# One encoder layer on eight cores: transposed input load, a second Fourier fold moved ahead of attention, token-block merge and norm, token-major down projection

### What does this kernel compute?

```python
def reference(x, ...):                       # x: (16, 2048, 1024), DEPTH = 1
    proj = x @ w_in                          # q, k, v: 24 heads x 64; u_f: 512; two gates: 1024 each
    for g, (window, dilation) in enumerate(((128, 1), (512, 4), (2048, 16))):
        o[g], lse[g] = dilated_window_attention(q, k, v of 8 heads, T5 bias, window, dilation)
    attn   = sum(softmax(lse over g) * o)                       # 512 wide
    y_four = real(fft2(u_f as 4 groups of 128, axes=(tokens, channels), "ortho")) @ w_fourier_out
    merged = sigmoid(gate_a) * (attn @ w_attn_out) + sigmoid(gate_f) * y_four
    h  = layer_norm(2**0.25 * x + merged @ w_out) * g1 + b1
    ff = square(relu(h @ w_up + b_up)) @ w_down + b_down        # 4096 hidden
    return layer_norm(2**0.25 * h + ff) * g2 + b2
```

### What does the change do?

The host also passes x with channels first (`xt`), which is loaded with a cast to bf16; for the second sequence this is issued during the MLP of the first. The Fourier branch now comes before attention and folds mirrored tokens twice, so that its tables are a quarter as long, in even and odd frequencies. In attention the two heads of a pair are worked on together. Gates are computed as tanh, all for the first 512 tokens partly inside the last attention step, then merge, output projection and first norm go by blocks of 512 tokens. The normalised rows are turned round in bf16, and the rows for the residual are written to DRAM and read back. The down projection takes hidden tokens as the stationary operand, so that its result has tokens first. The diff, cut to its core (`...` marks what is left out):

```diff
+    def load_x(s, tq):
+        dma("pool", xT[:, :, tq * 512:(tq + 1) * 512], xt_d[s, tq], writes=[xT_r[tq]])
...
-            for tt in range(16):
-                xs_ring.need(tt)
-                b = tt % 3
-                for half in range(2):
-                    bk, br = next_bank()
-                    for j in range(4):
-                        dc = half * 4 + j
-                        tr(bk[:, j * 128:(j + 1) * 128], xs[:, b, dc * 128:(dc + 1) * 128], [xs_r[b]], [br])
...
+            for tq in range(4):
+                drain(proj_steps(0, None, [tq]))
+                drain(v_steps(0, range(4 * tq, 4 * tq + 4), None))
+                if tq == 0:
+                    wv_ring.need(0)
+                drain(v_steps(1, [4 * r + tq for r in range(4)], "act", False))
...
+        def fold(c):
+            b = c % 2
+            lo = 1 if c == 0 else 0
+            n0 = 128 * c
+            xa = xT[:, :, n0 + lo:n0 + 128]
+            xar = xT[:, :, S - n0 - lo:S - n0 - 128:-1]
+            xb = xT[:, :, H - n0 - lo:H - n0 - 128:-1]
+            xbr = xT[:, :, H + n0 + lo:H + n0 + 128]
+            for q, (u, v, op) in enumerate(((xa, xar, ALU.add), (xa, xar, ALU.subtract),
+                                            (xb, xbr, ALU.add), (xb, xbr, ALU.subtract))):
+                tt("dve", lev1[:, q, :, lo:128], u, v, op, xT_r, [lev1_r[q]])
...
+            for q, (u, v, op) in enumerate(((0, 2, ALU.add), (0, 2, ALU.subtract),
+                                            (1, 3, ALU.subtract), (1, 3, ALU.add))):
+                tt("dve", lev2[:, b, q], lev1[:, u], lev1[:, v], op, [lev1_r[u], lev1_r[v]], [lev2_r[b * 4 + q]])
...
+        for e_ in range(2):
+            pb = [next_bank() for _ in range(3)]
+            for c in range(4):
+                for m in range(3):
+                    a, z = msl[m]
+                    mm(pb[m][0][0:z - a, :], AB[:, c * 4 + e_, a:z], dft[:, e_, c, :], c == 0,
+                       c == 3 and e_ == 1, [AB_r[c * 4 + e_], dft_r[e_]], [pb[m][1]])
...
+            def emit_qk(i):
+                sb[i] = [next_bank(), next_bank()]
+                for vi, (c, q0, w, bi, bcol) in enumerate(items[i]):
+                    for e2 in range(2):
+                        bk, br = sb[i][e2]
+                        b0 = 64 * e2
+                        mm(bk[:, bcol:bcol + w], qkv[b0:b0 + 64, 1, c * 128:(c + 1) * 128],
+                           qkv[b0:b0 + 64, 0, q0:q0 + w], vi == 0, False, qkr, [br], skip=True)
...
+        drain(gate_steps(range(5, 8)))
+        norm_rec()
+        for part in range(8):
+            norm_mul(3, part)
...
+                tt("pool", row, row, ln_v["ab1"], ALU.add, row_r + ln_v["ab1_r"], row_r)
+                dma("pool", row_s[tt_ * 128:(tt_ + 1) * 128, :], row, reads=row_r, writes=[row_sr[tt_]])
...
+                if not last_seq and fg == 6:
+                    load_x(s + 1, tq)
...
-                for fc in range(32):
-                    mm(bk[:, :], wdn[:, db, fc, :], hidT[:, fc, :], fc == 0, fc == 31, hidT_r + [wdn_r[db]], [br])
...
+                    for sub in range(4):
+                        for j in range(8):
+                            k = kc * 8 + j
+                            mm(bks[sub][0][:, :], hid[:, k, sub * 128:(sub + 1) * 128], wdn[wb_][:, j, :],
+                               k == 0, k == 31, [hid_r[k], wdn_r[wb_]], [bks[sub][1]])
```

More of the change, by code:

```diff
@@ L13 @@
 S = 2048
+H = S // 2
 D = 1024
 NSEQ = 2
-DFF = 4096
 ALPHA = 2.0 ** 0.25
@@ L122, in run @@
             for o in self.ops[e]:
+                need = {}
                 for d in o.deps:
[L124 to L127, removed]
+                    key = ("d", d.sem) if d.dma else ("e", d.eng)
+                    if need.get(key, 0) < d.val:
+                        need[key] = d.val
+                for key, val in need.items():
                     if waited.get(key, 0) >= val:
@@ L198, in reuse, with place @@
-    def reuse(self, name, start, nbytes, nres=1):
-        inherit = []
+    def place(self, name, start, nbytes, nres=1):
+        nbytes = (nbytes + 31) // 32 * 32
+        end = start + nbytes
+        assert start % 32 == 0 and end <= POOL_BYTES, (name, start, end)
+        inherit = {}
+        keep = []
         for reg in self.regions:
-            if reg[0] < start + nbytes and start < reg[1]:
-                reg[3] = False
+            if reg[0] < end and start < reg[1]:
                 for r in reg[2]:
-                    inherit += r.writers + r.readers + r.inherit
-        rs = [Res("%s_%d" % (name, i), inherit) for i in range(nres)]
-        self.regions.append([start, start + nbytes, rs, True])
-        return rs
@@ L209, in add_late @@
[L209 to L213, removed]
+                    r.dead = True
+                    for o in r.writers + r.readers + r.inherit:
+                        inherit[o.idx] = o
+                if start <= reg[0] and reg[1] <= end:
+                    continue
+            keep.append(reg)
+        self.regions = keep
+        rs = [Res("%s_%d" % (name, i), list(inherit.values())) for i in range(nres)]
@@ new lines, in build @@
+    cur = SeqIn(0)
+    cur.place_wv()
+    cur.wqk_ring.load(0, 0)
+    cur.wqk_ring.nxt = 1
+    load_x(0, 0)
+    cur.wv_ring.load(0, 0)
+    cur.wv_ring.nxt = 1
+    load_x(0, 1)
+    cur.wv_ring.need(0)
+    load_x(0, 2)
+    load_x(0, 3)
+    dma("sp", identb, identb_d, writes=identb_r)
+    dma("sp", ccsc, ccsc_d, writes=ccsc_r)
+    dma("sp", alt, alt_d, writes=alt_r)
+    dma("sp", bup, bup_d, writes=bup_r)
+    dma("sp", c512, c512_d, writes=c512_r)
+    kb.op("dve", lambda e: e.memset(mhalf, -0.5), writes=mhalf_r)
@@ new lines, in build, with place_V, flush_late, v_steps @@
+    for s in range(nseq):
+        sin = cur
+        wqk, wqk_r, wqk_ring = sin.wqk, sin.wqk_r, sin.wqk_ring
+        wv, wv_r, wv_ring = sin.wv, sin.wv_r, sin.wv_ring
+        tmp_late = []
+        V = [mem.view(Z0 + 16640 * g, BF16, [16, 8, 65]) for g in range(3)]
+        V_r = [None, None, None]
+        def place_V(g):
+            V_r[g] = mem.place("V%d" % g, Z0 + 16640 * g, 16640, 16)
+            Vm = V[g].rearrange("p c h e -> p (c h) e")[:, :, 64:65]
+            kb.op("pool", (lambda Vm: lambda e: e.memset(Vm, 1.0))(Vm), writes=V_r[g])
+        place_V(0)
+        place_V(1)
+        qk_off = [Z0 + 111360, Z0 + 82688]
+        qk = [mem.view(o_, BF16, [2, S]) for o_ in qk_off]
+        qk_r = [None, None]
+        late = []
+        def flush_late():
+            for fn in late:
+                fn()
+            late.clear()
+        def v_steps(g, cs, eng, ring=True):
+            d = GROUPS[g][1]
+            nkc = S // d // 128
+            if ring:
+                wv_ring.need(g)
+            for c in cs:
@@ new lines, in v_steps, with ev, proj_steps @@
+                    mm(bk[:, :], lhsT, wv[:, g % 2, dc, :], dc == 0, dc == 7, xr_ + [wv_r[g % 2]], [br])
+                    if dc == 7:
+                        def ev(bk=bk, br=br, c=c):
+                            evac_copy(V[g][:, c, :, 0:64], bk[:, :].rearrange("p (h e) -> p h e", h=8), [br],
+                                      [V_r[g][c]], eng=eng)
+                            bfree(br)
+                        late.append(ev)
+                    yield
+        def proj_steps(k, eng, tqs=range(4)):
+            d = GROUPS[pair_list[k][1]][1]
+            wb = k % 2
+            wqk_ring.need(k)
+            if 0 in tqs:
+                qk_r[wb] = mem.place("qk%d" % wb, qk_off[wb], 8192, 8)
+            for tq in tqs:
+                for which in range(2):
+                    bk, br = next_bank()
+                    for dc in range(8):
+                        mm(bk[:, :], wqk[:, wb, which, dc, :], xT[:, dc, tq * 512:(tq + 1) * 512],
+                           dc == 0, dc == 7, [xT_r[tq], wqk_r[wb]], [br])
+                        if dc == 7:
+                            dst = qk[wb][:, which, :].rearrange("p (r l) -> p r l", r=d)[
+                                :, :, tq * 512 // d:(tq + 1) * 512 // d]
+                            src = bk[:, :].rearrange("p (m r) -> p r m", r=d)
+                            def ev(dst=dst, src=src, bk=bk, br=br, which=which, tq=tq):
+                                evac_copy(dst, src, [br], [qk_r[wb][which * 4 + tq]],
+                                          scale=(0.125 if which == 0 else None), eng=eng)
+                                bfree(br)
+                            late.append(ev)
+                        yield
@@ new lines, in build @@
+        if s == 0:
+            wft = mem.view(wft_off, BF16, [4, D])
+            wft_r = mem.place("wft", wft_off, 8192)
+            dma("pool", wft, wft_d, writes=wft_r)
+            for tq in range(4):
[4 more added lines that the diff above has]
+                drain(v_steps(1, [4 * r + tq for r in range(4)], "act", False))
+            wv_ring.need(1)
+        else:
+            drain(proj_steps(0, None))
```

(164 more changed lines are left out.)

1373 lines of the change are left out of this document (575 added, 798 removed).

### What did one profiled run look like?

One profiled execution on the slowest core, in us unless ns is written; L12 is line 12 of the kernel. 1 busy time (PEld: TensorE's weight loads), 2 busy tenths in 40 slices (PEclk: granted clock), 3 DMA queues, 4 the chain that ended last, 5 costly groups with the idle time before them and its releaser, 6 DMA issues.

```text
span 2565.1 us, 43730 instructions; the slowest of 8 cores (2544.5 to 2565.1 us)
## 1 busy us (share of the span) xinstructions
PE 2235.8 (87%) x11166; PEld 1092.0 (43%) x11378; DVE 1082.3 (42%) x1929; ACT 784.4 (31%) x1434; POOL 160.7 (6%) x202
## 2 busy tenths in 40 slices
PE   1699888769989999999946999997999799999995
PEld 1345344334434444444423454443444344444442
DVE  0123554634354454545122236665434544445432
ACT  0344444312223233222112445442222422323220
POOL 0000000000000010101020000000000001011011
PEclk9899899889999999999979999997999899999998
DMA  8222646065323344434355102215212234444342
GB/s 174 79 42 33 101 67 91 20 148 132 67 83 124 111 177 148 169 128 171 139 126 136 19 16 43 39 31 133 83 26 83 91 132 156 157 148 163 126 156 82
DMA packets 51529, 266.10 MB, mean 104 GB/s; under 512 B 7938, under 2 KB 8066, under 8 KB 30860
## 3 DMA queue, kind: packets, MB, share of 16 engines
q1 hardware_dynamic: 37684, 207.19, 23.1%
q0 software_dynamic: 13600, 56.10, 13.6%
HBM read 302.30 MB, written 35.91 MB: 132 GB/s over the span
## 4 chain that ended last, share of the span: by engine, by line
PE 78%; DMA 9%; DVE 6%; issue 3%; ACT 2%; POOL 1%; SPq 0%; DVEq 0%; ACTq 0%; POOLq 0%
PE bank L343 71%; PE bank L341 5%; DMA pool<-x 3%; PE bank L346 2%; DMA pool<-rden_s 2%; DMA pool<-dft 2%; ACT pool L332 1%; DMA den_s<-pool 1%; DVE pool L335 1%; DVE pool L924 1%; DMA pool<-den_s 1%; DVE pool L527 1%; ACT pool L976 0%; DVE pool L953 0%; POOL pool L932 0%
## 5 line engine op out<-in xcount | busy, mean ns | idle before, releaser
L343 PE MATMUL bank<-pool 128*128 128x512 bf16 (+1 forms) x8680 | 1984.1, 382 | 133.3 <-DMA pool<-dft 30.3
L343 PEld LDWEIGHTS bank<-pool 128*128 128x128 bf16 x8892 | 863.4, 100 | 1131.0 <-issue 238.1
L332 ACT ACTIVATE pool<-bank 128x512 bf16<-128x512 f32 (+9 forms) x312 | 155.6, 505 | 422.3 <-PE bank L343 213.3
L341 PE MATMUL bank<-pool 64*128 64x256 bf16 (+8 forms) x1718 | 225.7, 247 | 64.1 <-DVE pool L631 45.5
L1044 DVE TENSOR_SCALAR pool<-bank,pool 128x512 f32<-128x512 f32 x256 | 186.8, 748 | 175.7 <-PE bank L343 147.9
L1048 ACT ACTIVATE pool<-pool 128x512 bf16<-128x512 f32 x256 | 160.1, 628 | 319.1 <-DVE pool L1044 158.3
L341 PEld LDWEIGHTS bank<-pool 128*65 128x65 bf16 (+2 forms) x1718 | 134.8, 105 | 187.8 <-issue 124.5
L621 ACT ACTIVATE pool<-bank 128x448 bf16<-128x448 f32 (+1 forms) x320 | 177.5, 568 | 115.9 <-PE bank L341 106.4
L631 DVE TENSOR_TENSOR pool<-pool 128x448 bf16<-128x448 bf16 (+1 forms) x320 | 128.1, 406 | 183.0 <-ACT pool L621 180.9
L346 PE MATMUL bank<-pool 128*128 128x128 f32 x768 | 109.9, 291 | 101.8 <-DMA pool<-x 79.0
L1059 DVE SCALAR_TENSOR_TENSOR pool<-bank,pool 128x512 f32<-128x512 f32 x64 | 48.1, 751 | 330.1 <-PE bank L343 258.0
(11 more groups left out here) (44 smaller groups left out, 643.8 us busy)
## 6 DMA issues: line engine op xcount, KB each, us to landing
pool<-wup_s SPq DMA_DIRECT2D x64, 1024.0 KB, 4.9
pool<-wdn_s SPq DMA_DIRECT2D x64, 1024.0 KB, 4.8
pool<-x SPq DMA_DIRECT2D x64, 512.0 KB, 4.4
out<-pool SPq DMA_DIRECT2D x32, 512.0 KB, 2.8
pool<-wqk POOLq DMA_DIRECT2D x24, 512.0 KB, 7.8
wup_s<-wup POOLq DMA_DIRECT2D x8, 1024.0 KB, 13.4
pool<-rden_s SPq DMA_DIRECT2D x8, 1024.0 KB, 7.4
wdn_s<-wdn POOLq DMA_DIRECT2D x8, 1024.0 KB, 12.1
```

Source lines behind the costliest of these rows:

```text
L332: return kb.op("act", lambda e: e.activation(out=out, in_=in_, func=AF.Copy), reads, writes)
L341: return kb.op("pe", lambda e: e.matmul(out, lhsT, rhs, start=start, stop=stop, skip_group_check=True), reads, writes)
L343: return kb.op("pe", lambda e: e.matmul(out, lhsT, rhs, start=start, stop=stop), reads, writes)
```

### What were the times without the change?

| | |
|---|---|
| three runs | 2569.15, 2599.88, 2822.74 us (median 2599.88) |
| span of the profiled execution, slowest core | 2565.1 us (cores: 2544.5 to 2565.1) |
| mean granted TensorE clock | 0.954 to 0.958 of full speed on all cores |
| busy: TensorE | 2235.8 us (87%) |
| busy: VectorE, ScalarE, GpSimd | 1082.3 us (42%), 784.4 us (31%), 160.7 us (6%) |
| DMA | 266.10 MB in packets, mean 104 GB/s |

### What happened to the run time?

Faster: a run takes 10.4% less time than it did.

The changed kernel takes 2290.43 to 2308.49 us (median of all six runs 2304.78) against 2567.29 us at lowest (median of all six 2600.86): 0.8956 of the time, 95% interval 0.8896 to 0.9016. That is about 268 us less; 2195 us with a range of 2110 to 2290 had been forecast.

What follows compares the result with a forecast made beforehand. TensorE was taken to bound the kernel, busy 2235.8 of 2565.1 us. 2565 - 85 - 65 - 30 - 17 - 50 - 30 - 80 + 20 = 2228 us, with further hidden waits likeliest 2195 us, range 2110 to 2290.

Steps and rivals of the forecast that it cites:

- 85 us on all f32 transposes: On TensorE, f32 transposes costing 109.9 us busy go; 256 bf16 ones, about 25 us by estimate, replace them: 85 us less.
- 65 us on the waits for x: Waits for x, 79.0 and 10.6 us, go for the second sequence and shrink for the first: 65 us less.
- 25 us of waits: In attention, two heads side by side lengthen ScalarE's and VectorE's stretches between dependent matmuls: 25 of the 45.5 us wait.
- 25 us because the two heads' score products use different halves of the array: In attention, score products of two heads side by side use different array halves: 25 us of work less.
- The wait of 30.3 us for the DFT tables: Fourier branch: the 30.3 us behind the DFT tables go, since those now load early; 30 us in the sum.
- the 80 forecast: Fourier branch: the second fold halves the DFT products, some 80 matmuls at 0.22 us: 17 us less.
- The waits for the norms' evictions: Norms: the evictions that delayed the norms and their transposes give another 30 us.
- the term for the clock: Large matmuls: about 100 us over 0.22 us each are the slow clock; 80 us of it given back.
- The forecast's idea about the boundary between the sequences: Sequence boundary: clock 0.82 against 1.00 inside the MLP; without its idle time, 80 us of slow clock come back.
- the waits at stage boundaries that the new interleaving also hides: Stage boundaries: further hidden waits bring the sum of 2228 us to a likeliest 2195 us.
- 20 us on such things: Added ahead of attention and merge: VectorE folding operations and the last pair's normalisation wait, about 20 us beyond what is hidden.
- The slower end that the forecast named: Norms: in-order GpSimd queue holds up each of 64 token blocks some 7 us: about 2640 us; slower by over 2% 0.02.

### Why was the prediction right in its direction and 105 us too low?

The changed kernel takes 0.8956 of the time, about 268 us less. The main cause of the gain is that TensorE has less to do and waits less: on core 1, whose records are whole, 172 us of 271 are busy time (2256.2 to 2084.3 us) and 99 us idle time (299.3 to 200.0). Of the 271 us, 86 came off before the first merge (where the attention and Fourier branches are joined), 136 between the merges of the two sequences and 49 behind the second. The parts that can be named, some by runs and some from the traces alone:

- **Input.** The forecast put 85 us on all f32 transposes and 65 us on the waits for x. Both were right: the transposes went from 109.9 us busy to 19.5 (25 had been put on the new ones, without a row), the waits from 89.6 to 25.4. With the transposed load alone the kernel before took 2513 us, 51 us less, while TensorE's idle time stayed the same. Issuing the load in the MLP before its use brought 10 to 20 us more, not the whole wait: with the load put back to the start of the second sequence, TensorE waited 56 us longer for x, but 16 us less for down weights and 14 us less behind the last norm.
- **Norms.** The transposes of the two norms are the other 512 of the 768: 68.1 us busy in the kernel with the load alone, 19.5 us after. This was read from the traces and not tried by itself.
- **Attention by pairs.** Forecast: 25 us of waits and 25 us because the two heads' score products use different halves of the array. With one head after the other through whole steps the changed kernel took 0.9154 of the time before in place of 0.8956, about 51 us: the sum was right, but not its split. TensorE's wait for VectorE's table products only fell from 45.5 to 32.6 us. With pairs kept and only the two heads' score products kept apart, it took 0.9060, about 27 us with a wide margin, and these products rose from 84.3 to 138.6 us busy (140.7 in the kernel before), so the two heads do share the array as forecast, and for some 55 us of busy time, not 25. The Trainium skill, "TensorE: Matmul & The Clock Gate", Part 3 "Packing small matmuls — row/col tiling", says that products on different row groups run at the same time; this trace agrees: products of the two heads start 4 ns apart, two of one head about 120 ns apart. The list does not need to alternate: with all products of one head listed ahead of the other's they still started in pairs, 7 ns apart (87.7 us, no change in time).
- **Fourier.** The wait of 30.3 us for the DFT tables is gone, and on cores with whole records the large matmuls fell from 8576 to 8512, 64 in place of the 80 forecast (14 us against 17). Read from the traces, not tried by itself.
- **Evictions.** The waits for the norms' evictions (20.4 us in the largest line) no longer appear.

What failed is the term for the clock: "about 100 us are the slow clock ... I give back 80 of it". The 100 us were the large matmuls' busy time less 0.22 us for each, on a core whose trace lacks records (8364 of 8576). On core 1, over 0.2164 us each (256 of them in 55.41 us in the last MLP of before), the excess is 104 us before (1959.7 us for 8576) and 87 us after (1928.9 us for 8512): 17 us came off, not 80, and most of the excess is not clock. In the traces of core 1 a large matmul starts 216 ns after the one ahead of it at full clock and 427 ns after it at the level of 1.2 GHz, where its record is over 600 ns long. 134 of them were so slow before and 139 after, about 30 us either way (an estimate), so on these matmuls the change gave back nothing. The rest of the excess is how busy time is counted: at the end of a stretch of large matmuls the last one counts with its whole record of 379 ns, though the next product begins before it ends (four of them show as 1.03 us, not 0.87). There are 439 such stretches before and 346 after, which at 0.16 us each makes 72 and 56 us; with the 30 us of clock this is the excess, both times. The Trainium skill, "Perfetto Trace Analysis", "Identifying the Most-Contended Engine", warns that matmul busy time is a bad measure of how near the engine is to its limit; this trace agrees, with those 1.03 us, though the page's reason is that pipelined instructions look smaller in the trace, and here they look longer.

The forecast's idea about the boundary between the sequences held, but it was worth little. The mean clock there rose from 0.82 to 0.95 over 130 us. In these 130 us before, though, TensorE on core 1 was idle for 58 us and busy at the low level for only 15. Over the whole span and all forms it was, by the trace's clock record, busy at the low level for 123.0 us before and 74.4 us after; at half speed that is some 24 us given back (an estimate). A run with extra matmuls in the waits lifted the mean clock on all cores from 0.954 to 0.969 up to 0.975 to 0.979 without a measurable change in time (0.8925 against 0.8956, with intervals that overlap). It mostly filled idle time (130 slow large matmuls in place of 139), so it doesn't show what the clock is worth.

The second failed step is "the waits at stage boundaries that the new interleaving also hides", 33 us on top. Waits were moved, not only hidden: with these 33 us the forecast's terms for waits come to 163 us (65 + 30 + 25 + 30 + 33 - 20), and idle time on core 1 fell by 99. Five that the kernel before did not have sum to 98.8 us on the slowest core: 27.9 us for the last pair's normalisation ahead of the merges, 21.7 us for the merge's sums, 17.9 us for down weights, 17.1 us at the first exponential, 14.2 us at the start of the second sequence; the forecast had put 20 us on such things. With the merge's sums on VectorE in place of GpSimd the time changed by no more than the intervals allow (0.8915), and most of the wait moved to VectorE. That all five are time in full was not tried. The slower end that the forecast named, GpSimd's queue holding up every token block of the norms, did not come: TensorE waited 21.7 us for GpSimd in all.

Without these two terms the forecast's own sum is 2565 - 85 - 65 - 30 - 17 - 50 - 30 + 20 = 2308 us, beside 2290.4 to 2308.5 measured. That it fits so well is partly luck, since its terms erred both ways: the clock gave back something, the heads side by side more than forecast, and the waits fell by less.

What stays open: the parts with a run of their own (load 51, early issue 10 to 20, pairs 51 us) and the two from the traces (norms 49, Fourier about 44 us) make 205 to 215 us of 268, if they add up, which was not tried. The rest, which includes stalls on evictions and the norms' order, was not separated.

### What carries over to other kernels?

A busy time divided by a count is not a rate of the engine unless the records are whole and the pieces do not overlap; before a clock term enters a forecast, count the matmuls that ran at the low level (here 134 and 139 records of over 600 ns in place of 379), since a low mean clock over a stretch in which the engine is mostly idle costs little. When a large reordering removes waits, list what each stage now waits for first: here 99 us of new waits stood against the old ones. Products that use half of the array's rows should stand next to a product on the other half; the order among them made no difference here.

### What did the runs show that was not expected?

- Between 60 and 100 us of the profiled run, behind the same waits at the start, TensorE was busy throughout on cores 0 and 3, but with a granted clock of 1.00 on the one and of 0.81 on the other. This is not a mean of the two levels: the trace of core 3 has 0.81 as one value from 53 to 120 us, and large matmuls started 263 ns after one another there, in place of 216. Core 2 had the same, and all cores of the die are at 1.00 later on. Core 3 got through 155 matmuls in place of 187; the same work costs it some 8 us in these 40 (an estimate). It ended 9 us later than core 0, but in the kernel before, without such a stretch, it ended 6.5 us later too. Core 0 first; the columns are the window, its length, busy us (and count) of TensorE's matmuls, its weight loads, VectorE, ScalarE and GpSimd, then the granted clock, the DMA share and GB/s:

```profile
60.00:100.00 40.00, 40.00 (x187) 19.35 (x186) 6.87 (x11) 9.22 (x16) 1.09 (x2) 1.00 0.12 17
```

```profile
60.00:100.00 40.00, 40.00 (x155) 16.79 (x152) 4.16 (x6) 7.80 (x13) 0.00 (x0) 0.81 0.08 13
```

- A load issued early is not free even when nothing waits for it: with x of the second sequence moved out of the first MLP, TensorE's waits for down weights on core 1 fell from 21.8 to 5.8 us.
